# Sliding and block attention units take turns within each quarter

### What is the reference?

```python
def hybrid_layer(x, c, positions, ...):
    h = adaln(rms_norm(x, g_mix), sh1, sc1)
    proj = h @ w_in            # q,k,v sliding | q,k,v block | two gates
    ...                        # RMS norm of each head and rotary on q and k
    y_a = swa_attention(q_a, k_a, v_a, sinks) @ w_o_swa    # 8 q heads, 2 kv heads, window 128
    y_b = moba_attention(q_b, k_b, v_b) @ w_o_moba         # 8 heads, own causal block of 256
                                                           # and the best 3 past blocks
    mixed = jax.nn.sigmoid(gate_a) * y_a + jax.nn.sigmoid(gate_b) * y_b
    x = x + gt1[:, None, :] * (mixed @ w_out)
    h = adaln(rms_norm(x, g_mlp), sh2, sc2)
    u = jnp.square(jax.nn.relu(h @ w_up))
    return x + gt2[:, None, :] * (u @ w_down)
```

### What does the change do?

In each quarter the list held the four sliding units and then the four block units. Now it holds one sliding unit, one block unit, and so on. Units are numbered in the order of the list, so the count that a sliding quotient waits for among the sliding quotients becomes `u // 2 + 1`.

```diff
         for s in range(NS):
             steps = []
-            for tq in range(4):
-                i = s * 4 + tq
+            nch = 4 * s + 4
+            for p in range(4):
+                i = s * 4 + p
                 ch = [i - 1, i] if i > 0 else [i]
                 for c in ch:
-                    steps.append((('sw', l, s, tq, c, c == ch[0], c == ch[-1]), 1.0))
-            nch = 4 * s + 4
-            for p in range(4):
+                    steps.append((('sw', l, s, p, c, c == ch[0], c == ch[-1]), 1.0))
                 for j in range(nch):
                     steps.append((('mo', l, s, p, j, j == 0, j == nch - 1), (4 - max(j - 4 * s, 0)) / 4 + 0.15))
@@
                     e.tensor_tensor(out=rcp[u % 2], in0=acc(1, 64)[:, :, :, 0], in1=esk[:, l], op=ALU.add).then_inc(v_d4, 1)
-                    dve.wait_ge(v_d4, (u // 8) * 4 + u % 8 + 1)
+                    dve.wait_ge(v_d4, u // 2 + 1)
                     e.reciprocal(out=rcp[u % 2], in_=rcp[u % 2]).then_inc(v_rcp, 1)
```

### What does the profiler show before the change?

How to read it: one execution, slowest core, us unless ns; L and a number is a source line. 1 busy time by engine, 2 the same in 40 slices (tenths; PEclk the granted TensorE clock), 3 DMA queues, 4 the chain that set the end, 5 groups by cost and what they waited for, 6 DMA issues and landing times.

```text
span 2176.1 us, 36156 instructions; the slowest of 8 cores (2169.5 to 2176.1 us)
## 1 busy us (share of the span) xinstructions
PE 1953.6 (90%) x12348; PEld 898.2 (41%) x12348; DVE 1221.2 (56%) x2040; ACT 899.1 (41%) x1326; POOL 318.4 (15%) x331
## 2 busy tenths in 40 slices
PE   1687968988989999999998997898898999999999
PEld 0233433434434444444444443343343444444444
DVE  4576855666656644444465686566665664444444
ACT  2465654555644311111245576355564431111110
POOL 1345710000003000000113483000000300000000
PEclk9799979999999999999999998999999999999999
DMA  9717570101028338360612036010102810404012
GB/s 190 185 28 125 102 132 1 40 7 34 2 68 131 54 59 136 59 107 1 125 60 84 25 69 113 15 40 2 39 2 69 131 25 1 78 1 78 1 44 112
DMA packets 34016, 139.96 MB, mean 64 GB/s; under 512 B 4400, under 2 KB 4528, under 8 KB 25520
## 3 DMA queue, kind: packets, MB, share of 16 engines
q0 software_dynamic: 15408, 85.14, 24.3%
q1 hardware_dynamic: 18432, 52.52, 7.6%
HBM read 203.90 MB, written 18.87 MB: 102 GB/s over the span
## 4 chain that ended last, share of the span: by engine, by line
PE 77%; DVE 10%; issue 6%; ACT 3%; DMA 2%; POOL 1%; DVEq 0%; ACTq 0%; SPq 0%; POOLq 0%
PE PS L540 77%; DVE SB L1162 1%; ACT SB L846 1%; DMA SB<-w_ada 1%; DVE SB L1073 1%; DMA SB<-pos 1%; DVE PS L969 1%; POOL SB L1264 1%; DVE SB L989 1%; DVE SB L928 1%; DVE SB L985 1%; DVE SB L953 0%; DVEq L65 0%; DVE SB L1101 0%; PE PS L688 0%
## 5 line engine op out<-in xcount | busy, mean ns | idle before, releaser
L540 PE MATMUL PS<-SB 128*128 128x512 bf16 (+3 forms) x12092 | 1941.2, 323 | 213.2 <-ACT SB L807 39.3
L540 PEld LDWEIGHTS PS<-SB 128*128 128x128 bf16 x12092 | 884.0, 98 | 1258.8 <-issue 439.4
L846 ACT ACTIVATE SB<-PS 128x1024 bf16<-128x1024 f32 (+3 forms) x382 | 328.9, 915 | 200.2 <-PE PS L540 199.2
L859 ACT ACTIVATE SB<-PS 128x512 f32<-128x512 f32 x256 | 151.9, 596 | 592.3 <-PE PS L540 586.1
L1183 DVE SCALAR_TENSOR_TENSOR SB<-PS,SB 128x512 bf16<-128x512 f32 x256 | 176.2, 691 | 278.1 <-ACT SB L859 277.8
L1191 DVE SCALAR_TENSOR_TENSOR SB<-PS,SB 128x512 f32<-128x512 f32 x256 | 192.1, 750 | 207.7 <-PE PS L540 206.7
L1264 POOL TENSOR_TENSOR SB<-SB 128x512 bf16<-128x512 f32 x64 | 66.7, 1075 | 775.5 <-PE PS L540 680.2
L1215 POOL TENSOR_TENSOR SB<-SB 128x512 f32<-128x512 bf16 x104 | 130.8, 1262 | 160.7 <-DVE SB L921 153.8
L1162 DVE SCALAR_TENSOR_TENSOR SB<-SB,PS 128x512 f32<-128x512 f32 x128 | 87.7, 685 | 111.4 <-PE PS L540 89.5
L853 ACT ACTIVATE SB<-PS 128x512 f32<-128x512 f32 x128 | 76.4, 597 | 143.9 <-PE PS L540 143.6
L824 ACT ACTIVATE SB<-SB 128x512 bf16<-128x512 f32 x96 | 67.5, 722 | 100.4 <-DVE SB L1073 100.2
(11 more groups left out here) (72 smaller groups left out, 534.1 us busy)
## 6 DMA issues: line engine op xcount, KB each, us to landing
SB<-w_ada POOLq DMA_DIRECT2D x40, 512.0 KB, 10.5
SB<-w_in POOLq DMA_DIRECT2D x16, 1024.0 KB, 21.6
SB<-w_up POOLq DMA_DIRECT2D x16, 1024.0 KB, 17.5
SB<-w_down POOLq DMA_DIRECT2D x16, 1024.0 KB, 23.1
SB<-x SPq DMA_DIRECT2D x4, 2048.0 KB, 17.2
SB<-x SPq DMA_DIRECT2D x32, 256.0 KB, 2.8
xsp<-SB SPq DMA_DIRECT2D x4, 2048.0 KB, 8.4
SB<-xsp SPq DMA_DIRECT2D x32, 256.0 KB, 3.1
```

Source lines behind the costliest of these rows:

```text
L540: return e.matmul(o, w, r, start=start, stop=stop)
L846: e.activation(out=Pb[i % 4][:, :, q0:512], in_=bank(sc, (2, 512))[:, :, q0:512], func=AF.Exp, scale=SCALE).then_inc(a_exp, 1)
L859: e.activation(out=sqs[n % 2], in_=m_bank['up', n], func=AF.Square).then_inc(a_usq, 1)
```

### What were the times without the change?

| | kernel before |
|---|---|
| time, median of 3 runs | 2312.77 us (2188.16 to 2466.64) |
| profiled execution, its own time | 2177.78 us |
| its span, slowest core | 2176.1 us (2169.5 to 2176.1 over the cores) |
| TensorE busy | 1953.6 us (90%) |
| VectorE busy | 1221.2 us (56%) |
| ScalarE busy | 899.1 us (41%) |
| GpSimd busy | 318.4 us (15%) |
| chain that ended last | TensorE 77%, VectorE 10%, issue 6%, ScalarE 3%, DMA 2% |

### What did the forecast say?

TensorE was taken to set the pace in attention; half of its sliding-mask and quotient waits, 13 us in both layers, less a third, gave about 8 us off 2312.8 us: 2305 us predicted, between 2170 and 2335.

### Faster or slower?

New time over old: 1.0078, so slower.

The change made the kernel slower by 0.8%: the ratio to the kernel before is 1.0078, 95% interval 1.0063 to 1.0093. The median is 2199.20 us over 9 runs, against 2188.16 us over the 9 runs of the kernel before beside them. The three runs known beforehand had a median of 2312.77 us because in some executions the cores of one die run at a lower clock, whatever the kernel; all ratios here leave such runs out, and the means over cores in the next table leave such dies out.

The account below looks back on a forecast made before the run.

Parts of the forecast that it names:

- TensorE sets the pace in the attention part: Attention part: TensorE busy 9.70 us of 10 us in a sliding stretch, 10.00 in block attention behind it.
- no work was added: Attention part: the change removes no instruction; the same work is issued in another order among the same projection matmuls.
- the sum: Both layers: half of two TensorE waits, 13 us, less a third, gives about 8 us gained, 0.4%.
- TensorE's waits for the sliding mask: Second layer: 6.1 us of TensorE waits at L985, half of them counted as won.
- units that now meet elsewhere: Both layers: a third taken off the 13 us gain for units meeting at other places.
- the term: Second layer: 6.5 us of TensorE waits for the quotient at L953, half of them counted as won.
- the stretch at 410 us: Sliding stretch placed in the second quarter: TensorE busy 9.70 us of 10 us, VectorE 7.68.
- The named way to be slower: 24 block-to-sliding switches: sliding mask queues behind block work, 1.5 us each, 36 us added, 2349 us; slower by over 2%: 0.07.

### Why was the prediction wrong?

It forecast a small gain, 8 us or 0.4%, and the kernel became slower by 0.78% (0.63 to 0.93%). The time itself, 2199.2 us, lay within the range of 2170 to 2335 us, yet that range owed its width to the scatter of the runs before, and the forecast of 2305 us was too high by 106 us because it started from their median of 2312.8 us. That the range held says nothing of the mechanism.

**What held.** TensorE sets the pace in the attention part, no work was added (36156 instructions in both kernels), and the difference lies in the eight attention quarters alone: they took 19.8 us more, all else 1.3 us less.

**The step that failed: the sum, in which the waits won by breaking up the row outweigh the waits that the added switches bring.** It added up TensorE's waits for the sliding mask (6.1 us in the second layer) and for the quotient (6.5 us), took half as won (13 us in both layers) and a third of that, 4 us, off for units that now meet elsewhere: 8 us gained. What was to be won was there for the mask. Before, 4.3 of the 6.1 us stood where a sliding unit follows a sliding one, and all 4.3 went away. But 7 of the 12 switches that the change adds to a layer brought a new wait, 0.23 to 1.62 us long, 6.1 us together or 12 us in both layers where 4 us were allowed, so that the wait for the mask rose to 7.9 us. For the quotient the term was wrong in itself: all these waits lie in the first quarter, 3.1 of the 6.5 us belong to block units, and 6.6 us are there after the change: nothing was won. The waits for the exponential (6.3 to 9.0 us) and for VectorE's product that frees a filler bank (8.0 to 9.9 us) grew too and had no term.

Two readings led there. The waits were taken by the line that released them, without looking where each stands. And the stretch at 410 us, called one of the second quarter, is the beginning of the third, where the row runs smoothly: in the second layer's third quarter TensorE had no idle time from 1448.61 to 1456.57 us among sliding units, though VectorE was busy 8.45 us of the 10 us from 1450 us on. A busy VectorE was no sign of a stop. The row made TensorE wait in the second quarter (0.40, 1.06 and 1.11 us) and the fourth (1.74 us).

**The main cause.** Three more times in each quarter a sliding unit follows a block unit, and there VectorE has the sliding masks to do on top of the block unit's closing work. It takes its work in the order of the list: the block unit's last masks, closing sum and quotient and a product and a sum of the filler stand ahead of two sliding masks of 0.64 us. At a traced switch the inputs of the masks were there at 1490.84 us and the masks started at 1493.11 us; TensorE waited 0.76 us for them and 1.02 us for the filler's product behind them. With the sliding masks left out of both orders, the new order costs 8.0 us in place of 21.1 (mean spans of the cores; 8.8 in place of 18.5 in the profiled executions), and its loss in the first and third quarters is gone. So somewhat more than half of the loss is shown to hang on the sliding masks. Their place behind the filler's work is a smaller part: with the masks set ahead of it, 6.1 of the 21.1 us came back, and nothing of the loss in the first quarters did.

**The clock added to it.** TensorE's own busy time in the attention quarters grew by 6.8 us for the same matmuls (mean of the cores). It spent 65.4 us of them at half clock in place of 54.9, which is, as an estimate, about 5 us of the loss. The prediction had no term for that.

**The named way to be slower.** The prediction also named how the change could lose: the sliding mask queued behind the block unit's closing work at each of 24 added switches, 1.5 us each, 36 us. That is the mechanism found, mis-sized: 7 of 12 switches of a layer show such a wait, 0.5 us on the mean of all 12. The measured loss of about 20 us was half as much, and it isn't a price for each switch: with the units in twos (8 added switches) the ratio was 1.0001 (0.9990 to 1.0011).

**What stays open.** About 8 us of the loss don't hang on the sliding masks. Between the two kernels without masks they sit in the second and fourth quarters (11.2 us, of which the first and third give back 1.9) and come with longer waits for the exponential (6.5 to 9.8 us in the second layer) and for the filler's banks (7.8 to 9.1 us). The loss changes its quarter when the filler is shared out otherwise: with equal filler weights for all block steps the new order costs 17.0 us, most of it in the third quarters. Thin filler at the block units' ends was tried as its cause and fell. How the masks cost 7.7 us in the first quarters, where TensorE hardly waits for them directly, wasn't isolated. Nor was it isolated why units in twos escape; the traces show that their idle time equals that of the kernel before, 92.0 us against 92.2, and that TensorE waits 3.1 us in the second layer for the sliding mask, where it was 6.1 before and 7.9 in turns.

### What carries over to other kernels?

Putting two kinds of unit in turns removes the waits between units of one kind and adds a seam between the kinds. Count both: list what stands in the helping engine's queue at each new seam before counting its busy time. A wait that names a line says who came last, not which order would be better; look where in the stretch each one happens, and to which unit it belongs. Here short runs of one kind (in twos) cost nothing measurable and strict turns cost 0.8%; and the clock added about 5 us to 13 us of new idle time.

### What did the runs show of the hardware?

- Leaving out 40 us of masks on VectorE, for which TensorE was seen to wait 12.2 us, made the kernel 23.3 us faster by the mean span of its cores (ratio 0.9885). TensorE's time at its lower clock level fell from 105.4 to 87.9 us of the span, which by the matmul spacings at the two levels (427 and 216 ns) is worth up to about 9 us, an estimate. In the one profiled execution of each kernel it fell by more, from 54.9 to 25.8 us in the attention quarters.
- Idle time and time at the lower level don't move together exactly. With the masks set ahead in the queue, idle time in the quarters fell by 6.5 us, and time at the lower level rose, from 65.4 to 70.0 us there and from 118.0 to 124.6 us of the whole span over all executions; as an estimate, about a third of what the idle time gave was lost by it.
